# Triangular inversion in a gated-DeltaNet head: Z = L X and its transpose kept in PSUM, in place of X and its transpose kept in SBUF

**Profile.** One profiled execution on the slowest core, in us unless ns is written; L12 is line 12 of the kernel. 1 busy time (PEld: TensorE's weight loads), 2 busy tenths in 40 slices (PEclk: granted clock), 3 DMA queues, 4 the chain that ended last, 5 costly groups with the idle time before them and its releaser, 6 DMA issues.

```text
span 1926.8 us, 25110 instructions
## 1 busy us (share of the span) xinstructions
PE 1837.1 (95%) x10358; PEld 1107.9 (57%) x10358; DVE 1023.1 (53%) x1714; ACT 635.0 (33%) x1052; POOL 364.3 (19%) x294
## 2 busy tenths in 40 slices
PE   6999999999999998999999999999999999999996
PEld 4777877887788776888743333333333333333332
DVE  7456655665652546433554554544545445463557
ACT  5323322332242556111423233232332323323234
POOL 0334323423343322445100000000000000000001
PEclk9999999999999998999999999999999999999999
DMA  8222222222222221553989999999999999999998
GB/s 281 70 66 77 56 67 66 66 66 67 66 75 66 66 66 44 197 165 128 352 337 418 426 427 427 427 426 426 427 428 427 426 426 426 428 426 426 420 426 341
DMA packets 147267, 503.39 MB, mean 261 GB/s; under 512 B 16680, under 2 KB 107048, under 8 KB 117840
## 3 DMA queue, kind: packets, MB, share of 16 engines
q1 hardware_dynamic: 142208, 492.70, 65.0%
q0 software_dynamic: 4944, 9.05, 1.2%
HBM read 496.88 MB, written 13.76 MB: 265 GB/s over the span
## 4 chain that ended last, share of the span: by engine, by line
PE 67%; DMA 22%; DVE 7%; ACT 2%; issue 2%; POOL 0%; SPq 0%; POOLq 0%; DVEq 0%; ACTq 0%
DMA ring<-in_w_up 21%; PE bank L2445 17%; PE bank L2019 10%; PE bank L2020 9%; PE bank L2021 9%; PE bank L2454 4%; PE bank L2418 4%; DVE half L1400 2%; PE bank L2169 1%; PE bank L2160 1%; PE bank L2178 1%; DVE att L1606 1%; DVE sc L1601 1%; DVE sc L1621 1%; PE bank L2474 1%
## 5 line engine op out<-in xcount | busy, mean ns | idle before, releaser
L2445 PE MATMUL bank<-ring,xbT 128*64 128x512 f32 x2048 | 469.4, 601 | 30.4 <-DMA ring<-in_w_up 29.7
L779 POOL TENSOR_TENSOR wlo<-raw,whi 128x512 fp32r<-128x512 f32 x232 | 312.7, 1379 | 524.5 <-ACT whi L909 369.6
L1853 DVE TENSOR_TENSOR r<-r,bank 128x512 f32<-128x512 f32 x464 | 287.5, 682 | 180.9 <-PE bank L2418 180.9
L2445 PEld LDWEIGHTS bank<-ring,xbT 128*64 128x64 f32 x2048 | 145.3, 137 | 306.3 <-issue 303.8
L2019 PE MATMUL bank<-hTh,wlo 128*128 128x512 f32 x704 | 299.3, 425 | 1.4 <-POOL wlo L779 0.8
L2020 PE MATMUL bank<-hTl,whi 128*128 128x512 f32 x704 | 276.8, 393 | 0.0
L2021 PE MATMUL bank<-hTh,whi 128*128 128x512 f32 x704 | 276.2, 392 | 0.0
L2454 PE MATMUL bank<-ring,hidT 128*64 128x512 f32 x976 | 216.3, 595 | 0.5 <-ACT hidT L1201 0.5
L1858 DVE TENSOR_TENSOR yhl<-yw,yhl 64x512 fp32r<-64x512 f32 x120 | 82.7, 690 | 207.6 <-ACT yhl L1223 204.8
L825 POOL DMA_INDIRECT xb<-h_scr,idx_tok x32 | 31.7, 992 | 835.2 <-PE bank L2430 825.6
L909 ACT ACTIVATE whi<-raw 128x2048 fp32r<-128x2048 f32 x50 | 95.6, 1913 | 198.4 <-PE bank L2021 198.4
(11 more groups left out here) (364 smaller groups left out, 2041.2 us busy)
## 6 DMA issues: line engine op xcount, KB each, us to landing
ring<-in_w_down SPq DMA_DIRECT2D x61, 2048.0 KB, 23.6
ring<-in_w_gate SPq DMA_DIRECT2D x59, 2048.0 KB, 25.9
ring<-in_w_up SPq DMA_DIRECT2D x59, 2048.0 KB, 21.4
raw<-in_w_in SPq DMA_DIRECT2D x44, 1024.0 KB, 5.7
raw<-in_w_o SPq DMA_DIRECT2D x16, 1024.0 KB, 5.1
ring<-in_w_gate SPq DMA_DIRECT2D x10, 1024.0 KB, 10.9
ring<-in_w_up SPq DMA_DIRECT2D x10, 1024.0 KB, 7.5
xt<-in_x SPq DMA_DIRECT2D x4, 1024.0 KB, 8.9
```

What stands on the lines that cost most here:

```text
L779: i = pool.tensor_tensor(wlo[sl][:, part, :], raw[sl][:, :].rearrange("p (k n) -> p k n", k=KD)[:, part, :], whi[sl][:, part, :].bitcast(F ...
L1853: dve.tensor_tensor(v, v, comb_bank(q, tt)[:, :], ALU.add).then_inc(comb_done, 1)
L2445: i = mm(GU[SLOTS * h:SLOTS * (h + 1), :], xT_[:, k, :], w[:, at_ * F:(at_ + 1) * F], start=k == 0, stop=k == KD - 1)
```

**Timings so far.**

| what | value |
|---|---|
| time, median of three runs | 1930.67 us (1928.47 to 1933.01) |
| span of the profiled execution | 1926.8 us |
| PE busy over the span | 1837.1 us (95%) |
| DVE busy over the span | 1023.1 us (53%) |
| one head, 400.69 to 465.69 us: PE busy | 64.87 of 65.00 us |
| the same: DVE, ACT, POOL busy | 39.89, 20.43, 22.43 us |
| granted PE clock there | 1.00 |
| start to start of one k-step's three matmuls, undisturbed (433.39 to 434.07 us) | 0.68 us |

**Reference program.**

```python
    L = jnp.where(strict, jnp.einsum('nbhik,nbhjk->nbhij', kb, kc) * decay, 0.0)
    eye = jnp.eye(CHUNK, dtype=f32)
    rhs = jnp.concatenate([vb, kb * jnp.exp(gc)[..., None]], -1)
    sol = lax.linalg.triangular_solve(L + eye, rhs, left_side=True, lower=True, unit_diagonal=True)
    u, w = sol[..., :dv], sol[..., dv:]
    attn = jnp.einsum('nbhik,nbhjk->nbhij', qc, kc) * decay
```

**Modification.** The running product Z = L X and its transpose stay in two PSUM banks, and each level adds to them (`start=False`): level l forms the masked block A of Z on VectorE, copies Z^T to SBUF, and TensorE then makes both 64x64 products of the level in one go, 16 matmuls. X is no longer updated at each level; it is formed once behind the last one, as I - Z. The corner is done by two short steps of 4 matmuls each, with k-steps between. L is made strictly lower by a second `affine_select` on GpSimd. The k-steps are dealt out anew: 10 in place of 14 ahead of level 0, then 4, 4, 4, 4, 4, 3, 3, 2 in place of 2 behind each of the twelve groups. In VectorE's program level l now reads the products made by level l - 1, and one tap of `conv(it, 1)` stands behind each of `level(2)` to `level(5)`.

```diff
@@ -102,9 +101,7 @@
...
-            k[:, K_M1T:K_M1T + H] = np.concatenate([m.T[:H, :H], m.T[H:, H:]])
+        k[:, K_MASK + l * H:K_MASK + (l + 1) * H] = (1.0 if l == 0 else -1.0) * np.concatenate([m[:H, :H], m[H:, H:]])
...
@@ -200,8 +197,8 @@
             T[n] = at("gd_" + n, o, [P, S])
             o += 2 * KB
         x64 = at("x64", ATT + 2 * KB * names.index("X"), [P, TT, H])
-        xt64 = at("xt64", ATT + 2 * KB * names.index("X") + KB, [P, TT, H])
-        a64 = at("a64", ATT + 2 * KB * names.index("A"), [P, TT, H])
+        zt64 = at("zt64", ATT + 2 * KB * names.index("X") + KB, [P, TT, H])
+        a64 = [at(f"a64_{i}", ATT + 2 * KB * names.index("A") + KB * i, [P, TT, H]) for i in range(2)]
         vn = at("vn", o, [P, P]); o += 512
         rr = at("rr", o, [P, P]); o += 512
         st = at("st", o, [P, P]); o += 512
...
@@ -792,7 +787,9 @@
             def iteration(it, gdn=True, last=False):
                 if gdn:
                     pool.wait_ge(dec_exp, it)
-                    ed = T["Ed"][:, :].rearrange("p (c i) -> p c i", c=TT)
+                    ed, es = (T[name][:, :].rearrange("p (c i) -> p c i", c=TT) for name in ("Ed", "LT"))
+                    pool.affine_select(out=es, in_=ed, compare_op=ALU.is_ge, fill=0.0, base=-1,
+                                       pattern=[[0, TT], [-1, P]], channel_multiplier=1).then_inc(dec, 1)
                     pool.affine_select(out=ed, in_=ed, compare_op=ALU.is_ge, fill=0.0, base=0,
                                        pattern=[[0, TT], [-1, P]], channel_multiplier=1).then_inc(dec, 1)
                 for j in range(0 if gdn else 1, 4):
...
@@ -1450,30 +1447,25 @@
                 dve.wait_ge(kn_step, nth(n, KN, 3))
 
             def gdn1(n):
-                dve.wait_ge(dec, n)
+                dve.wait_ge(dec, nth(n, 2, 0))
                 dve.wait_ge(gram_qk, nth(n, 2, 0))
                 for c in range(TT):
                     i = dve.scalar_tensor_tensor(out=tiles("L")[:, c, :], in0=B0[:, c * P:(c + 1) * P],
-                                                 scalar=kn[:, K_L, c:c + 1], in1=tiles("Ed")[:, c, :],
+                                                 scalar=kn[:, K_L, c:c + 1], in1=tiles("LT")[:, c, :],
                                                  op0=ALU.mult, op1=ALU.mult)
                 i.then_inc(LA_done, 1)
                 dve.wait_ge(gram_qk, 2 * n)
                 dve.wait_ge(gc_row, n)
+                dve.wait_ge(dec, 2 * n)
...
             def values(n):
-                dve.wait_ge(tr_done, nth(n, 2, 0))
-                for h in range(2):
-                    i = dve.tensor_tensor(xt64[HALVES[h], :, :], diag("LT", h), wide(K_M1T, HALVES[h]), ALU.mult)
-                i.then_inc(x_init, 1)
-                dve.wait_ge(x_init, nth(n, 4, 2))
-                dve.tensor_tensor(xt64[:, :, :], wide(K_ID64), xt64[:, :, :], ALU.subtract).then_inc(x_init, 1)
                 dve.wait_ge(kn_root, n)
                 dve.reciprocal(kn[:, K_V, :], kn[:, K_V, :]).then_inc(kn_step, 1)
                 dve.wait_ge(kn_step, nth(n, KN, 4))
@@ -1486,27 +1478,26 @@
                                          op0=ALU.mult, op1=ALU.mult).then_inc(q_sq, 1)
 
             def level(l, n):
-                dve.wait_ge(lx, nth(n, LEVELS, l))
-                if l == 0:
+                dve.wait_ge(z_ps, nth(n, LEVELS + 1, l - 1))
+                if l == 1:
                     dve.wait_ge(tr_ps, nth(n, 4, 2))
-                if l < LEVELS - 1:
-                    dve.tensor_tensor(a64[:, :, :], ps64(B0), mask(l + 1), ALU.mult).then_inc(am, 1)
-                    dve.wait_ge(xa, nth(n, LEVELS - 1, l))
-                    if l:
-                        dve.wait_ge(xu, nth(n, LEVELS - 1, l - 1))
...
-                    dve.tensor_tensor(x64[used, :, :], x64[used, :, :], ps64(B1, used), ALU.subtract).then_inc(xu, 1)
-                else:
-                    dve.tensor_copy(a64[HALVES[1], :, :], ps64(B0, HALVES[1])).then_inc(am, 1)
-                dve.wait_ge(xat, nth(n, LEVELS, l))
-                if l < LEVELS - 2:
-                    dve.tensor_tensor(xt64[:, :, :], xt64[:, :, :], ps64(B2), ALU.subtract).then_inc(xtu, 1)
-                elif l == LEVELS - 2:
-                    for h in range(2):
-                        i = dve.tensor_tensor(diag("XT", h), xt64[HALVES[h], :, :], ps64(B2, HALVES[h]), ALU.subtract)
-                    i.then_inc(xtu, 1)
-                else:
-                    dve.tensor_scalar(tiles("XT")[HALVES[0], :, HALVES[1]], ps64(B2, HALVES[0]), -1.0, None, ALU.mult).then_inc(xtu, 1)
+                dve.tensor_tensor(a64[l % 2][:, :, :], ps64(B1), mask(l), ALU.mult).then_inc(a_done, 1)
+                dve.wait_ge(zt_ps, nth(n, LEVELS + 1, l - 1))
+                dve.tensor_copy(zt64[:, :, :], ps64(B2)).then_inc(zt_done, 1)
+
+            def inverse_blocks(n):
+                dve.wait_ge(z_ps, nth(n, LEVELS + 1, LEVELS - 1))
+                dve.tensor_tensor(x64[HALVES[0], :, :], wide(K_ID64, HALVES[0]), ps64(B1, HALVES[0]), ALU.subtract).then_inc(x_done, 1)
+                dve.wait_ge(zt_ps, nth(n, LEVELS + 1, LEVELS - 1))
+                for h in range(2):
+                    i = dve.tensor_tensor(diag("XT", h), wide(K_ID64, HALVES[h]), ps64(B2, HALVES[h]), ALU.subtract)
+                i.then_inc(zt_done, 1)
+
+            def inverse_corner(n):
+                dve.wait_ge(z_ps, (LEVELS + 1) * n)
+                dve.tensor_copy(a64[0][HALVES[1], :, :], ps64(B0, HALVES[1])).then_inc(a_done, 1)
+                dve.wait_ge(zt_ps, (LEVELS + 1) * n)
+                dve.tensor_scalar(tiles("XT")[HALVES[0], :, HALVES[1]], ps64(B0, HALVES[0]), -1.0, None, ALU.mult).then_inc(zt_done, 1)
 
             def scan(n, between):
                 for c in range(TT):
@@ -1547,14 +1538,14 @@
                     values(it)
                 if not last:
                     conv(it, 0)
-                if gdn:
-                    level(0, it)
-                    level(1, it)
-                for l in range(2, LEVELS):
+                for l in range(1, LEVELS):
                     if gdn:
                         level(l, it)
-                    if not last:
+                    if not last and l > 1:
                         conv(it, 1, [l - 2])
+                if gdn:
+                    inverse_blocks(it)
+                    inverse_corner(it)
                 if not last:
                     decay_columns(it + 1)
 
@@ -2142,46 +2133,43 @@
                 for c in range(TT):
                     i = pe.transpose(BS[:, c * P:(c + 1) * P], ch("v", c), ident)
                 i.then_inc(tr_ps, 1)
-                feed(14)
+                feed(10)
 
                 pe.wait_ge(tr_done, 2 * n)
-                pe.wait_ge(x_init, 4 * n)
+                pe.wait_ge(x_init, 2 * n)
                 for l in range(LEVELS):
                     if l:
-                        pe.wait_ge(xu, nth(n, LEVELS - 1, l - 1))
-                    last = l == LEVELS - 1
-                    if last:
-                        for c in range(TT):
-                            i = mm(B0[HALVES[1], c * H:(c + 1) * H], ch("LT", c)[HALVES[0], HALVES[1]], x64[HALVES[0], c, :],
-                                   start=True, stop=True)
-                    else:
-                        for c in range(TT):
-                            for r in HALVES:
-                                i = mm(B0[r, c * H:(c + 1) * H], ch("LT", c)[r, r], x64[r, c, :], start=True, stop=True)
-                    i.then_inc(lx, 1)
-                    feed(2)
-                    pe.wait_ge(am, nth(n, LEVELS, l))
-                    if l:
-                        pe.wait_ge(xtu, nth(n, LEVELS, l - 1))
-                    if not last:
-                        for c in range(TT):
-                            for r in HALVES[:1 if l == LEVELS - 2 else 2]:
-                                i = mm(B1[r, c * H:(c + 1) * H], xt64[r, c, :], a64[r, c, :], start=True, stop=True)
-                        i.then_inc(xa, 1)
-                    if last:
-                        for c in range(TT):
-                            i = mm(B2[HALVES[0], c * H:(c + 1) * H], a64[HALVES[1], c, :], ch("XT", c)[HALVES[1], HALVES[1]],
-                                   start=True, stop=True)
-                    else:
-                        for c in range(TT):
-                            for r in HALVES:
-                                i = mm(B2[r, c * H:(c + 1) * H], a64[r, c, :], xt64[r, c, :], start=True, stop=True)
-                    i.then_inc(xat, 1)
-                    feed(2)
+                        pe.wait_ge(a_done, nth(n, LEVELS, l - 1))
+                        pe.wait_ge(zt_done, nth(n, LEVELS + 1, l - 1))
+                    for c in range(TT):
+                        for r in HALVES:
+                            lhs, a = (zt64[r, c, :], a64[l % 2][r, c, :]) if l else (ch("LT", c)[r, r], x64[r, c, :])
```

(55 more changed lines are left out.)

**Outcome.** The kernel now needs 1.2% more time.

The changed kernel takes 1954.6 us (median of four, 1953.84 to 1957.11) against 1931.84 us before (four, 1928.47 to 1934.01): 22.8 us slower, a ratio of 1.0124 on record, 95% interval 1.0112 to 1.0136 (the two medians as they stand give 1.0118). The prediction had the direction, 1939 us, and a range that ends at 1945 us; the time lies above it.

What follows compares the result with a forecast made beforehand. The prediction took TensorE to bound the eight heads (64.87 of 65.00 us busy); waits of 1.6 and 3.2 us in seven heads against 3.0 saved in each of eight gave +9.6 us, so 1939 us, range 1926 to 1945.

Steps and rivals of the forecast that it cites:

- what the products save: TensorE, heads: six levels with one group of 16 matmuls each, and a 0.2 us wait gone; 3.0 us less per head, 24 in all.
- the first wait: Before level 1, seven heads: conv(it, 0) holds VectorE until 437.5, mask and copy need 0.9 more; TensorE waits 1.6 us.
- the second wait: Before level 3, seven heads: a conv(it, 1) tap needs the strip ending at k-step 32; TensorE waits about 3.2 us.
- The sum: All eight heads: 7 x (1.6 + 3.2 - 3.0) - 3.0 = +9.6 us, little of it hidden later.
- The other side: Level 3: the second wait doesn't bind, ScalarE or the tap being earlier; about 1918 us; faster by over 0.2% had chance 0.20.
- the alternative's sum: All eight heads without the second wait: 7 x (1.6 - 3.0) - 3.0, leaving about 1918 us.

**Why the prediction was right in direction and too low.**

**The main cause, as measured.** The change made the kernel 22.8 us slower because, with the k-steps dealt out anew, VectorE's fixed order put a convolution tap, whose input wasn't there yet, in front of the mask that the fourth doubling step of the inversion (level 3) needs. TensorE stood 3.1 us there in each of seven heads and in six of them ran at half clock for a stretch afterwards. With the taps moved one level later and nothing else touched, the kernel took 1921.6 us: 33.0 us less than the changed kernel, and less than the kernel before.

**Right: what the products save.** The prediction took 3.0 us per head off TensorE for two groups of small matmuls per level becoming one of 16. With the k-steps back in place, no wait was left and a head took 61.93 us against 65.00: 3.1 us.

**Right: the first wait.** Level 1's mask was expected 1.6 us late, behind the convolution of the first strip, conv(it, 0), which holds VectorE. It cost 1.50 us (5.53 us between levels in place of 4.03).

**Right: the second wait, its reason and its size.** The first tap of the next strip's convolution, conv(it, 1), was expected to hold level 3 for 3.2 us, by ScalarE's copy of its input coming 2.6 us after the strip's last k-step (three 128x512 matmuls of the input projection that fill TensorE's time). It cost 3.14 us, and VectorE stood 7.68 us in front of the tap.

**The step that failed: a wait was priced at its length.** The sum, seven heads with 1.6 and 3.2 us of waits and 3.0 saved, and 3.0 saved in the eighth, +9.6 us, took every k-step and level at its old speed, so it had no term for the clock behind a wait. But after 3.1 us of idleness TensorE's granted clock was about 0.5 for 3.6 us, in six of seven heads, and level 3 to level 4 took 5.54 us instead of 4.03. That is a term of 1.5 to 1.6 us in five heads and 2.8 in the first, 10.6 us in all, that the sum lacked. With twelve unread matmuls put into the wait, the clock stayed at 1.00, a head took 66.63 us in place of 68.1, and head 8 came 11.5 us earlier. Per head the sum with this term is -3.1 + 1.5 + 3.1 + 1.5 = 3.0 us; measured 68.09 - 65.00 = 3.09. The Trainium skill, "TensorE: Matmul & The Clock Gate", section "HAM oscillation — how this bites in real kernels", says that long enough waits between bursts of matmuls put the array back on its lower clock, so that the next burst starts slow. This case's traces agree in the main, with 0.53 granted behind the 3.1 us wait of head 6 and 1.00 behind the 1.4 us one; in one head of seven the clock stayed at 1.00 behind a wait of 3.1 us too.

**Also missing: the first head.** It lost 6.2 us, not 3.1. Its half clock behind the second wait cost 2.8 us (6.83 us from level 3 to level 4 in place of 4.03). And level 0 started at 109.24 us, against 107.51 with the taps moved. Both kernels wait about 2.6 us for v ahead of it, but in the changed kernel TensorE then ran at 0.50 for 3.4 us, and with the taps moved at 1.00. So these 1.7 us are the clock again. Why the same wait was followed by the half clock in one execution and not in the other isn't shown.

With these terms the sum closes: seven heads with waits of 1.50 and 3.14 us, 32.5 us; eight savings of 3.08, -24.6; the clock, 10.6 + 1.7. That is 20.2 us, and head 8's first copy of the state came 20.3 us later than in the kernel before.

**Also missing: the first expert.** In the profiles it adds 7.0 us behind the heads (5.4 us without a visible releaser, then about 4 us at half clock). It was absent from both profiles of the kernel before, and from those of two variants whose TensorE program was longer than the changed kernel's. In each of the three profiles with the wait, a packet that fetches 16 KB of instructions starts within it, 2.6 us before the matmuls, and in the four without the wait there is none there. The prediction expected later stages to hide a little; instead the two profiled executions differ by 28.7 us: 20.3 by head 8, 1.3 by the output projection, 7.0 here. The medians differ by 22.8 us, because the profiled execution of the kernel before was the fastest of its four (1928.47 us) and that of the changed kernel the slowest (1957.11 us). How much of the 7.0 us the other executions have stays open.

**The other side.** The prediction named 1918 us if the second wait did not bind. With that wait removed by order alone, the time was 1921.6 us. By head 8 that kernel was 14.0 us ahead of the one before, against the 12.8 us of the alternative's sum, so the heads were well priced; the profile gives back 6.6 us from the output projection to the first expert's down product.

**What to carry to other kernels.**

When work is taken off the busiest engine, or its filler is moved, check for each step of every other engine's fixed queue that its input still comes before the next thing that the busy engine needs from that queue; a step that was free can block there. Price a wait of TensorE as its length plus what the half clock can cost behind it. Here that was 1.5 us or more on top of 3.1 in six heads of seven, 1.7 us on top of 2.6 in one kernel and nothing in two others, and nothing on top of 1.4. Here 4 k-steps taken from behind levels 2 to 5 and put back ahead of the first level were worth 41.6 us (1954.6 against 1913.0), more than the whole saving of the algorithm (24.8 us by head 8).

**What the runs showed of the hardware.**

- The granted clock didn't fall at once. In head 6 it was still 1.00 in the whole of the 3.1 us wait and fell as the matmuls started again; it was back at 1.00 after 3.6 us of work. In head 4 the same wait left it at 1.00, and with 42 small matmuls added at the program's start it was head 5 that was spared. So one length of wait had two outcomes.
- A convolution tap with two SBUF inputs on VectorE took 1.68 us (5.04 for three) beside GpSimd's subtraction, whose own pieces took 1.64 us at the time, and 0.74 us with GpSimd idle. The three taps are what holds VectorE before level 1's mask. The Trainium skill, "SBUF — State Buffer", section "SBUF: two separate sides", says that such a VectorE operation and a GpSimd one exclude each other from a shared pair of ports, if the GpSimd one reads SBUF, as this subtraction does; the durations agree, and no run here sets the ports apart from another cause.
- TensorE stood 5.4 us behind the conditional jump ahead of the first expert in the changed kernel, and 4.6 and 5.3 us in two others of the same instruction count. In those with more instructions it did not stand there, though they differ only in instructions long before it. A packet that fetches instructions fell within each of the three waits and into none of the other four profiles' gaps.
